# Two tiles ahead of three norms on unscaled input, GpSimd's weight subtraction in parts, and several waits moved

### What does this kernel compute?

```python
def _rms(x, g):
    xf = x.astype(F32)
    y = xf * lax.rsqrt(jnp.mean(xf * xf, axis=-1, keepdims=True) + EPS)
    return (y * g.astype(F32)).astype(x.dtype)
...
def _layer(x, pos, ...):
    u = _rms(x, norm_mix)
    (dn_qkv, dn_z, dn_b, dn_a, r_q, r_k, r_v, r_g,
     a_q, a_k, a_v, i_q, i_k, i_w, gate) = _split_cols(jnp.einsum('bld,dc->blc', u, w_in))
...
    o_a, dn_s_new = _chunked_recurrence(q, k, heads(v, DN_HEADS), g, beta, dn_s0)
...
    o_b, ret_s_new = _chunked_recurrence(rq, rk, heads(r_v, RET_HEADS), g_r, None, ret_s0)
...
    o_c = attend(heads(a_q, ATT_HEADS), k_c, v_c, heads(i_q, IDX_HEADS), i_k, i_w)
...
    h = x + jnp.einsum('bld,de->ble', jnp.sum(gates * br, axis=2), w_o)
    a, ffn_conv_new = _causal_conv(jnp.einsum('bld,df->blf', _rms(h, norm_ffn), w_up), ffn_conv0, ffn_conv_w)
    a_gate, a_val = jnp.split(a, 2, axis=-1)
    y = h + jnp.einsum('blf,fd->bld', jax.nn.silu(a_gate) * a_val, w_down)
```

### What does the change do?

The tiles ik and iq0 of layer 1 and the first two up tiles of both layers now read x times the norm's gain, without the reciprocal root; VectorE multiplies their outputs by the root as it takes them from PSUM. The column sums of these three norms are made within the first of the two tiles, in two banks. GpSimd's weight subtraction goes in pieces of two slices. TensorE waits for the index queries' copies later, the transposes of the small index weights and the first attention logits stand within a dense tile, the zeroing for retention and one of the selection rounds stand elsewhere, and two of three value pages at the start of a delta-rule chunk stand behind a later product. Not shown below: the plan of the gate steps with slightly moved shares, ScalarE's part of the first up tiles, the order in which GpSimd takes weight tiles and input slices around these norms, the splits of layer 1's carried states put after the last down tile, and two loads of weight tiles at other places.

```diff
@@ -917,8 +925,12 @@
 
             t = T(u, i)
             po.wait_ge(w_hi.sem, w_hi.at(t))
-            po.tensor_tensor(split_view(lo, t), tile_of(t), split_view(hi, t).bitcast(F32), ALU.subtract).then_inc(
-                w_lo.sem, w_lo.next(t))
+            low, high, whole = split_view(lo, t), split_view(hi, t), tile_of(t)
+            n_k = whole.shape[1]
+            for k in range(0, n_k, 2):
+                ks = slice(k, min(k + 2, n_k))
+                part = po.tensor_tensor(low[:, ks], whole[:, ks], high[:, ks].bitcast(F32), ALU.subtract)
+            part.then_inc(w_lo.sem, w_lo.next(t))
 
         def input_rest(k):
 
...
@@ -979,6 +998,8 @@
                 mm = both_halves(out, wh[:, k, :], wl[:, k, :], ah[:, k, :], al[:, k, :], k == 0, k == n_k - 1)
                 if k == n_k - 1:
                     mm.then_inc(PJ[slot].filled, 1)
+                elif used is not None:
+                    mm.then_inc(pe_out.sem, pe_out.next((used, k)))
                 if between is not None:
                     between(k)
 
@@ -1019,6 +1040,15 @@
                     mm.then_inc(pe_out.sem, pe_out.next((key, k)))
             mm.then_inc(PJ[slot].filled, 1)
 
+        def sums_by_halves(key, banks, ready, src):
+
+            for half in range(2):
+                pe.wait_ge(banks[half].drained, banks[half].claim(key))
+            ready()
+            for half in range(2):
+                pe.matmul(banks[half].ap[:, 0:HT], ones, src[:, half * HT:half * HT + HT],
+                          start=True, stop=True).then_inc(banks[half].filled, 1)
+
         def value_sums(h):
 
             for half in range(2):
...
@@ -1061,18 +1094,29 @@
         def u_ready(k):
             made = pool_out if k % 2 else vec_out
             pe.wait_ge(made.sem, made.at(('u', k)))
-        dense_tile('ik', 1, 'ik', 0, g.uhi, g.ulo, u_ready)
-        dense_tile('iq0', 0, 'iq', 0, g.uhi, g.ulo)
+
+        def raw_ready(k):
+
+            pe.wait_ge(vec_out.sem, vec_out.at(('raw', layer, k), head))
         if layer == 0:
+            dense_tile('ik', 1, 'ik', 0, g.uhi, g.ulo, u_ready)
+            dense_tile('iq0', 0, 'iq', 0, g.uhi, g.ulo)
             turn_states(0)
-        pe.wait_ge(PJ[1].drained, PJ[1].at('ik'))
-        pe.wait_ge(X[1].drained, X[1].claim('small'))
-        for c in range(5):
-            cs, n = chunk_of(c)
-            mm = pe.transpose(X[1].ap[0:n, c * 12:c * 12 + 12], g.smallT[:, cs], ident[0:12, 0:12])
-        mm.then_inc(X[1].filled, 1)
-
-        dense_tile('iq1', 1, 'iq', 1, g.uhi, g.ulo)
+        else:
+            dense_tile('ik', 1, 'ik', 0, g.uhi, g.ulo, raw_ready, between=lambda k: sums_by_halves(
+                'rms0', X[2:4], squares_summed, g.xsum) if k == 5 else None)
+            dense_tile('iq0', 0, 'iq', 0, g.uhi, g.ulo, used='raw_used')
...
@@ -1080,12 +1124,13 @@
             mm = pe.transpose(x[0:n, c * 64:c * 64 + 64], g.ik[0:64, cs], ident[0:64, 0:64])
         mm.then_inc(X[0].filled, 1)
 
-        pe.wait_ge(act_out.sem, act_out.at('iqs'))
-
         def prompt_scores(i):
 
             qb, h = i // H + 1, i % H
             n, b0, bank = (qb + 1) * P, 64 * (h % 2), X[2 + i % 2]
+            if i == 0:
+                pe.wait_ge(PJ[0].drained, PJ[0].at('iq0'))
+                pe.wait_ge(PJ[1].drained, PJ[1].at('iq1'))
             pe.wait_ge(bank.drained, bank.claim(('is', qb, h)))
             mm = pe.matmul(bank.ap[:, 0:n], g.iq[b0:b0 + 64, h // 2, qb * P:qb * P + P], g.ik[b0:b0 + 64, 0:n],
                            start=True, stop=True)
@@ -1101,6 +1146,8 @@
         def sample_products(s):
 
             pe.wait_ge(X[1].drained, X[1].at(('kidxT', s)))
+            if s == 0:
+                pe.wait_ge(act_out.sem, act_out.at('iqs'))
             for q in range(2):
                 pe.wait_ge(X[q].drained, X[q].claim(('sT', s, q)))
...
@@ -1260,10 +1307,8 @@
                 keys_turned(KEY_TURNS.index((h, k)))
             elif h and k == 4:
                 values_turned(h - 1)
-        for h in range(H):
-            dense_tile(('av', h), h % 2, f'av{h // 2}', h % 2, g.uhi, g.ulo, between=lambda k: turns(h, k))
-        values_turned(3)
-        turn(X[2], 'vTs', P, NS, [g.akv[:, 4 + h, SEQ:NT] for h in range(H)], P)
+            elif (h, k) == (H - 1, 6):
+                logits(0)
         steps = [(qb, h) for qb in range(4) for h in range(H)]
 
         def logits(i):
@@ -1274,8 +1319,10 @@
             mm = pe.matmul(X[i % 2].ap[:, 0:n], g.out_att[:, h, qb * P:qb * P + P], g.akv[:, h, 0:n],
                            start=True, stop=True)
             mm.then_inc(X[i % 2].filled, 1)
-
-        logits(0)
+        for h in range(H):
+            dense_tile(('av', h), h % 2, f'av{h // 2}', h % 2, g.uhi, g.ulo, between=lambda k: turns(h, k))
+        values_turned(3)
+        turn(X[2], 'vTs', P, NS, [g.akv[:, 4 + h, SEQ:NT] for h in range(H)], P)
         for i in range(len(steps) + 2):
             if i + 1 < len(steps):
...
@@ -1431,8 +1479,7 @@
             levels = levels_of(c)
             pages = iter(range(VALUES_FIRST + VALUES_EACH * c, VALUES_FIRST + VALUES_EACH * c + VALUES_EACH))
             if c < 4:
-                for _ in range(3):
-                    value_page(next(pages))
+                value_page(next(pages))
             gates(('start', c))
             if c < 4:
                 pe.wait_ge(inv_in.sem, inv_in.at(c))
@@ -1480,6 +1527,8 @@
                 mm = pe.matmul(x[:, h * n:h * n + n], g.d_kb[0:n, h * P:h * P + P], g.d_tt[0:n, h * n:h * n + n],
                                start=True, stop=True)
             mm.then_inc(X[1].filled, 1)
+            for i in pages if c < 4 else ():
+                value_page(i)
             gates(('kc', c))
             pe.wait_ge(X[1].drained, X[1].at(('kc', c)))
             pe.wait_ge(vec_out.sem, vec_out.at(('qd', c)))
...
@@ -1576,14 +1625,24 @@
             pe.wait_ge(made.sem, made.at(('hn', k)))
         for i in range(4):
             dense_unit(f'wo{i}', [('wo', 2 * i), ('wo', 2 * i + 1)], m_ready if i == 0 else None)
-        column_sums('rms1', 0, [((lambda: pe.wait_ge(vec_out.sem, vec_out.at('hsquares'))), g.f_sum)])
+
+        def raw_h_ready(k):
+
+            pe.wait_ge(vec_out.sem, vec_out.at(('hraw', k)))
+
+        def hidden_sums(k):
+
+            if k == 5:
+                sums_by_halves('rms1', X[0:2], lambda: pe.wait_ge(vec_out.sem, vec_out.at('hsquares')), g.f_sum)
+        dense_tile(('up', 0, 0, 0), 0, 'up0_0', 0, g.hhi, g.hlo, raw_h_ready, hidden_sums)
+        dense_tile(('up', 0, 0, 1), 1, 'up0_0', 1, g.hhi, g.hlo)
 
 
         for f in range(2):
-            for j in range(FH):
+            for j in range(1 - f, FH):
                 for i in range(2):
                     dense_tile(('up', f, j, i), i, f'up{f}_{j}', i, g.uhi, g.ulo,
-                               h_ready if (f, j, i) == (0, 0, 0) else None)
+                               h_ready if (f, j, i) == (0, 1, 0) else None)
             if f and layer + 1 < DEPTH:
                 turn_params(layer + 1)
...
+            ac.wait_ge(act_out.sem, act_out.count)
+
+        def rsqrt_halves(out, banks, key, scale, made):
+
+            for half in range(2):
+                ac.wait_ge(banks[half].filled, banks[half].at(key))
+                act(out[:, half * HT:half * HT + HT], banks[half].ap[:, 0:HT], ACT.Ln, scale=scale, bias=g.eps()).then_inc(
+                        banks[half].drained, 1)
+            for half in range(2):
+                ac.wait_ge(banks[half].drained, banks[half].at(key))
             act(out, out, ACT.Exp, scale=-0.5).then_inc(act_out.sem, act_out.next(made))
...
+            act(g.uhi[:, k, :], g.x[:, k, :], scale=par('mix', k)).then_inc(act_out.sem, act_out.next(('rawh', l, k)))
+
         def copy_params(l):
 
...
                 square(0, k)
             prep(0)
-        rsqrt(g.rstd0[:, :], PJ[0], 'rms0', 1.0 / D, 'rstd0')
+        if layer == 0:
+            rsqrt(g.rstd0[:, :], PJ[0], 'rms0', 1.0 / D, 'rstd0')
+        else:
+            rsqrt_halves(g.rstd0[:, :], X[2:4], 'rms0', 1.0 / D, 'rstd0')
         for k in range(KD):
             ac.wait_ge(vec_out.sem, vec_out.at(('uf', k)))
+            if layer and k < KD - 1:
+                ac.wait_ge(pe_out.sem, pe_out.at(('raw_used', k)))
+            elif layer:
...
@@ -2157,12 +2242,15 @@
             if k >= 2:
                 ac.wait_ge(vec_out.sem, vec_out.at(('hs', max(1, k - 2))))
             act(g.f_sq[k % 2], g.x[:, k, :], ACT.Square).then_inc(act_out.sem, act_out.next(('hsq', k)))
+            act(g.hhi[:, k, :], g.x[:, k, :], scale=par('ffn', k)).then_inc(act_out.sem, act_out.next(('hrawh', k)))
             ac.wait_ge(act_out.sem, act_out.count)
-        rsqrt(g.f_act[:, :], PJ[0], 'rms1', 1.0 / D, 'rstd1')
+        rsqrt_halves(g.f_act[:, :], X[0:2], 'rms1', 1.0 / D, 'rstd1')
         for k in range(KD):
             ac.wait_ge(vec_out.sem, vec_out.at(('hf', k)))
```

(162 more changed lines are left out.)

32 lines of the change are left out of this document (24 added, 8 removed).

### What did one profiled run look like?

One profiled execution on the slowest core, in us unless ns is written; L12 is line 12 of the kernel. 1 busy time (PEld: TensorE's weight loads), 2 busy tenths in 40 slices (PEclk: granted clock), 3 DMA queues, 4 the chain that ended last, 5 costly groups with the idle time before them and its releaser, 6 DMA issues.

```text
span 2746.4 us, 53043 instructions
## 1 busy us (share of the span) xinstructions
PE 2599.7 (95%) x21242; PEld 2416.2 (88%) x21242; DVE 1491.3 (54%) x2221; ACT 1130.4 (41%) x2221; POOL 825.2 (30%) x378
## 2 busy tenths in 40 slices
PE   6999989999999989999979999999999998999999
PEld 4888978898879989999968889788988898999998
DVE  4386667733336656246335857675423376561662
ACT  4531444452234355245445324445322353552553
POOL 2231311221113444444332223112211143444442
PEclk8999999999999989999989999999999999999999
DMA  6323325546636322332332233353665562223322
GB/s 199 93 79 109 98 89 163 156 153 200 203 109 221 116 71 83 95 93 79 106 89 79 68 104 110 93 171 117 196 198 160 156 228 62 78 74 104 93 69 70
DMA packets 386595, 331.98 MB, mean 121 GB/s; under 512 B 54462, under 2 KB 326560, under 8 KB 385838
## 3 DMA queue, kind: packets, MB, share of 16 engines
q10 hardware_dynamic: 261076, 186.25, 22.8%
q1 hardware_dynamic: 125274, 142.34, 16.9%
HBM read 283.46 MB, written 45.07 MB: 120 GB/s over the span
## 4 chain that ended last, share of the span: by engine, by line
PE 78%; DVE 10%; DMA 4%; ACT 3%; issue 2%; SPq 1%; ACTq 0%; POOL 0%; DVEq 0%
PE big L966 53%; PE aux L1036 3%; PE big L958 3%; PE big L960 3%; PE big L959 3%; DVE mx L2295 2%; PE aux L1323 2%; DMA d_pad<-in_cache_v 1%; DVE sel L2297 1%; PE big L1383 1%; DMA d_conv<-in_cache_v 1%; DVE s_pT L2297 1%; PE big L1300 1%; DMA d_pad<-in_state_dn 1%; DVE h_gain L2834 1%
## 5 line engine op out<-in xcount | busy, mean ns | idle before, releaser
L920 POOL TENSOR_TENSOR w_lo<-w_raw,w_hi 128x1024 fp32r<-128x1024 f32 (+3 forms) x358 | 803.5, 2245 | 1851.0 <-ACT w_hi L1618 1851.0
L966 PE MATMUL big<-uhi,w_hi 128*128 128x272 f32 x3168 | 698.0, 302 | 42.5 <-DVE ulo L2268 16.9
L966 PE MATMUL big<-uhi,w_lo 128*128 128x272 f32 x3168 | 664.6, 292 | 0.0
L966 PE MATMUL big<-ulo,w_hi 128*128 128x272 f32 x3168 | 663.1, 291 | 0.0
L966 PEld LDWEIGHTS big<-uhi,w_hi 128*128 128x128 f32 x3168 | 505.4, 192 | 102.6 <-issue 73.8
L966 PEld LDWEIGHTS big<-ulo,w_hi 128*128 128x128 f32 x3168 | 507.5, 192 | 0.0
L966 PEld LDWEIGHTS big<-uhi,w_lo 128*128 128x128 f32 x3168 | 504.6, 192 | 0.0
L1618 ACT ACTIVATE w_hi<-w_raw 128x1024 fp32r<-128x1024 f32 (+3 forms) x358 | 341.8, 955 | 264.7 <-PE big L966 205.5
L958 PE MATMUL big<-uhi,w_hi 128*128 128x272 f32 x768 | 245.9, 320 | 2.1 <-ACT gate_out L1618 2.1
L960 PE MATMUL big<-uhi,w_lo 128*128 128x272 f32 x768 | 224.8, 293 | 0.0
L959 PE MATMUL big<-ulo,w_hi 128*128 128x272 f32 x768 | 224.6, 293 | 0.0
(11 more groups left out here) (389 smaller groups left out, 3945.6 us busy)
## 6 DMA issues: line engine op xcount, KB each, us to landing
w_raw<-in_w_in ACTq DMA_DIRECT2D x68, 1024.0 KB, 5.5
w_raw<-in_w_up ACTq DMA_DIRECT2D x88, 512.0 KB, 5.0
kpage<-in_cache_k SPq DMA_DIRECT2D x128, 256.0 KB, 2.7
w_raw<-in_w_down ACTq DMA_DIRECT2D x32, 704.0 KB, 4.6
d_conv<-in_cache_v SPq DMA_DIRECT2D x64, 256.0 KB, 3.2
d_pad<-in_cache_v SPq DMA_DIRECT2D x64, 256.0 KB, 3.0
scratch_g<-gate_out ACTq DMA_DIRECT2D x48, 272.0 KB, 2.5
sig<-scratch_g SPq DMA_DIRECT2D x48, 272.0 KB, 3.5
```

What stands on the lines that cost most here:

```text
L920: po.tensor_tensor(split_view(lo, t), tile_of(t), split_view(hi, t).bitcast(F32), ALU.subtract).then_inc(w_lo.sem, w_lo.next(t))
L966: mm = pe.matmul(out[:, half, 0:HT], w, x[:, half * HT:half * HT + HT], start=first, stop=last)
```

### How long did it take before?

| what | value |
|---|---|
| time, median of 3 runs | 2759.83 us (2754.49 to 2760.95) |
| the profiled execution's own time | 2748.16 us |
| its span | 2746.4 us |
| TensorE matmuls (PE) busy | 2599.7 us, 95% |
| VectorE (DVE) busy | 1491.3 us, 54% |
| ScalarE (ACT) busy | 1130.4 us, 41% |
| GpSimd (POOL) busy | 825.2 us, 30% |
| GpSimd's w_lo<-w_raw,w_hi | 358 instructions, 803.5 us, mean 2245 ns |
| mean granted TensorE clock | 0.975 of full speed |
| chain that ended last | PE 78%, DVE 10%, DMA 4%, ACT 3%, issue 2%, SPq 1% |

### What did the forecast say?

TensorE, busy 2599.7 of 2746.4 us, was taken to bound the kernel. Norms (27 us) and moved waits summed to 40 us, less 2 for GpSimd's instructions and a late pair: 2759.8 - 38 gives 2722 us, range 2706 to 2743.

### Did it help?

Change in run time: -2.4%.

The changed kernel takes 2689.47 us (2684.84 to 2693.37) where the kernel before, timed beside it, takes 2757.16 us. The ratio is 0.9757, with a 95% interval of 0.973 to 0.9784: 67 us less by the ratio, between 60 and 74. The forecast was 38 us less and a range that ended at 2706 us. The direction was right and the size was not.

The account below looks back on a forecast made before the run.

Parts of the forecast that it names:

- GpSimd's subtraction in parts: GpSimd's weight subtraction cut up shortens operations beside it, about 1 us in each norm, within the 9 us counted per norm.
- the additional instructions: GpSimd's extra instructions, which share a 2 us deduction with the late-read second feed-forward pair.
- a pair of tiles that is read out late: Second feed-forward pair, its bank read out only after VectorE's last pair; shares the 2 us deduction with GpSimd's instructions.
- The early tiles: At three norms, two tiles of about 6 us each on unscaled input win back 9 us a norm, 27 in all.
- what fills a norm: Two tiles of about 6 us enter each 20 to 24 us stretch; the third still waits for the last pairs.
- The moved waits: Waits moved outside the norms: index queries about 4 us, first retention chunk about 5, value pages 3, logits 1.
- the index queries' 6.5 us: TensorE's wait at the index queries gives back about 4 of 6.5 us; the last tile's copy is still awaited.
- the first retention chunk's wait: TensorE's 7.6 us wait behind VectorE's selection rounds gives back about 5 us.
- the value pages': Of 7.0 us waited for value pages on one set of buffers, 3 us come back.
- the first logits: The attention logits, moved elsewhere, give 1 us.
- The rival of the forecast: 1,000 more GpSimd instructions delay weights or stop VectorE oftener, recurrences' waits outgrow the norms' gain: 2775 us; slower 0.03.
- The multiplications behind the root: VectorE's and GpSimd's pairs of slices after the root stay, 2.66 us for two multiplications before each pair's split.

### Why was the prediction right about the direction and wrong about the time?

**The main cause of the miss is GpSimd's subtraction in parts.** The forecast put it at about 1 us in each norm, inside the norms' count, and took 2 us off for the additional instructions and for a pair of tiles that is read out late. Alone in the kernel before, the parts take off 25.5 us (2752.8 to 2727.2); put back to one instruction in the changed kernel, they cost 21.8 us (2691.9 to 2713.7). The failed step is this term of the sum: the one addition of squares that took 2.16 us beside a GpSimd instruction was read as an event at the norms, and it was an event of every stage. Counted over the trace of the kernel before, 103 of VectorE's element-wise operations last over 2 us; with the parts alone 6 do, and the durations of all 1,567 element-wise operations together fall from 1139.9 to 1029.9 us. Without the parts the change gives 39 us (2752.8 to 2713.7), near the forecast's 38, of which about 3 were the parts'. That nearness is in part luck, as the terms below show.

**The mechanism** is that a GpSimd instruction and VectorE operations of some kinds shut each other out: those with two inputs in SBUF, and scalings. A 32x512 scaling in the retention of the sample rows took 2.10 us beside a 2.41 us GpSimd instruction, and 0.47 us beside parts. MAX8, which reads one SBUF operand, took 1.25 us either way. In the kernel before with only the subtraction cut, ScalarE's busy time stayed as it was (1130.8 us), GpSimd's grew, and VectorE's fell by 109.5 us for the same instructions. Taking the holds away in some other way, with GpSimd's subtraction left whole, was not tried. The length decides: with one instruction of about 2.4 us a tile the loss is all there, with parts of about 1.3 us some 10 us of it is back, with parts of about 0.75 us 24 us, and parts of about 0.46 us bring no more (23 us). That the parts made GpSimd 218 us busier, 825.2 to 1043.6, did not matter, as it waits for the next weight tile for over 1,500 us.

**Where those 21 to 25 us lie.** Set against each other at the last output and down tiles, the traces with and without the parts show 5.6 us won in the branches of layer 0, 10.5 us in norm and branches of layer 1, and only 2.5 and 2.3 us in the feed-forward parts with their norms, where dense tiles follow on each other and a held VectorE is seldom waited for, although the holds there are as long. This is one execution of each kernel: with parts of one slice the same four stretches gave 5.3, 4.4, 3.8 and 3.8 us (in the same order), so the 10.5 is no fixed size. In the retention stretches the same matmuls took 71.4 and 69.3 us instead of 75.2 and 75.0, and the granted clock rose from 0.91 to 0.96 and 0.98. Over the span 11.8 us came as shorter matmuls and 9.2 as less idle time, so a look at TensorE's waits alone sees less than half of what a held VectorE costs.

**The early tiles** were forecast at 9 us a norm, 27 us in all. Taking them out of the changed kernel costs 25.9 us (2691.9 to 2717.8; the intervals leave 14 to 38), but that edit also took back the later place of the state transposes, which the forecast gave no term. Matched at equal tiles, the two traces show 8.9 and 8.1 us at the two feed-forward norms, as forecast; at layer 1's first norm 6.1 us at the end of its third tile, of which 2.9 are left at the end of layer 1's branches; and 8.1 us at layer 0's last down tile, 17.2 us against 9.1. There the transposes of layer 1's carried states stood ahead of the tile and TensorE waited 3.7 us for ScalarE's copy before them; behind the tile they wait for nothing. So the norms gave about 20 us and not 27, and the agreement of the sum is luck. That the transposes' place alone gives the 8.1 us was not tried. The reasoning on what fills a norm held: two tiles of 6 us fill the stretch in which the root is made, and the third tile still waits for the last slices, in layer 0's feed-forward norm 1.3 us for VectorE and 2.5 us for GpSimd.

**The moved waits** were forecast at 13 us, 11 after the deduction. Together with the parts they take 9.4 us more off than the parts alone (2727.2 to 2717.8), a difference whose intervals overlap. The waits that were aimed at lost more than that: the index queries' 6.5 us are gone, the first retention chunk's wait fell from 7.6 to 3.2 us (the parts alone bring it to 4.7), the value pages' from 12.3 to 5.1 us. But TensorE now waits 11.4 us for the copies of gate tiles, which was 2.1, 9.2 us for d_mt to be read back from memory and 3.7 us for VectorE's tile `gate`, which were no waits before. Part of the gain turned into those three. Which of the moves made each of them was not tried and stays open. The forecast's 1 us for the first logits did not show on balance: in the attention, TensorE's wait for VectorE's normalised rows fell from 3.9 us with the parts alone to 2.0, and that for the transposed probabilities rose from 6.4 to 8.3.

**The rival of the forecast**, that 1,000 more GpSimd instructions stop VectorE oftener or make weights late (2775 us), had the sign wrong. There are 914 more GpSimd instructions, and VectorE operations do meet one oftener (842 of them with the parts alone, 606 before), but each meeting is shorter by more.

**What is still held.** The multiplications behind the root, which the forecast left as they are (2.66 us a pair), are held as well: in the feed-forward norms of the kernel before, the first of a pair takes 1.90 us beside GpSimd's 1.34 us split of an input slice, and 0.73 us without it, three times in each norm. With the parts alone this is unchanged. Cutting that split too was not tried.

### What carries over to other kernels?

A long GpSimd instruction beside VectorE work can hold VectorE until it ends. Where GpSimd has slack, cut the instruction until one piece is about as long as the VectorE operations beside it (here 0.74 us beside 0.69), and look for VectorE groups whose longest time is several times their shortest: that spread, and not TensorE's list of waits, shows the price. A norm in front of a matmul can be hidden by multiplying unscaled input first and scaling the outputs, for as many tiles as the root takes to make. When a change has several parts, price each of them over the whole trace, even one that looks like an aid to another, and before a removal is read as the price of one part, look what else it took out.

### What did the runs show of the hardware?

- The fixed part of a GpSimd subtraction is small. The medians are 0.46 us for 128x128, 0.74 for 128x256, 1.29 for 128x512 and 2.40 for 128x1024, so roughly 0.2 us fixed and 2.2 us for each 1,024 elements of a row, an estimate from these four.
- The hold goes by kind of operation: MAX8 on one SBUF operand took 1.25 us beside GpSimd and without it, a scaling of 32x512 took 2.10 instead of 0.47 us, a multiplication of 128x544 with two SBUF operands 1.90 instead of 0.73.
- A hold can pass to the next operation: with two GpSimd instructions a tile, a 128x32 multiplication behind a 128x512 one took 1161 ns where it took 194 with one.
- Removing short holds of VectorE raised TensorE's mean granted clock in the retention stretches from 0.91 to 0.96 and 0.98, and over the whole span shorter matmuls gave 11.8 us where less idle time gave 9.2.
